# A two-layer hybrid backbone: another order of chunk tiles in the first unit of each down projection

## What was changed

In the first unit of every down projection the work on the two output tiles is interleaved. Tile 0 takes all chunk tiles but the last, tile 1 the first half of the chunk tiles, then tile 0 the last one, then tile 1 the other half. In the loop of the first two chunks this holds for the first unit of both passes. The waits and the matmuls are the same ones; their order is another.

```diff
+            def split_jobs(u, last, free, arrive):
+
+                for t, ks in ((0, range(last - 1)), (1, range(last // 2)), (0, (last - 1,)), (1, range(last // 2, last))):
+                    if 0 in ks:
+                        free(t)
+                    for k in ks:
+                        if t == 0:
+                            arrive(k)
+                        for n, (w, a) in enumerate(((w_hi, g_hi), (w_hi, g_lo), (w_lo, g_hi))):
+                            for th in range(2):
+                                ins = mm(pair[t][:, 512 * th:512 * th + TH], w[:, u % 2, 256 * k + P * t:256 * k + P * t + P],
+                                         a[:, k, TH * th:TH * th + TH], k == 0 and n == 0, k == last - 1 and n == 2)
+                    if last - 1 in ks:
+                        ins.then_inc(job_done, 1)
+
...
                 def square_units(first, k, act):
                     with pe.Fori(0, 2) as i:
...
+                        split_jobs(first, k, lambda t: free_at(t, first), arrive_first)
+                        u = first + 1
+                        arrive_slot[0] = u % 2
+                        for t in range(2):
+                            free_at(t, u)
+                            feature_job(L, u, square_cols(t), t, k, (g_hi, g_lo), lambda kk, t=t: arrive(kk, u, t))
...
-                for u in (U_DOWN[2], U_DOWN[2] + 1):
-                    arrive_slot[0] = u % 2
-                    for t in range(2):
-                        pair_free(L, t, u)
...
+                split_jobs(U_DOWN[2], CHUNKS[2], lambda t: pair_free(L, t, U_DOWN[2]), last_g)
+                u = U_DOWN[2] + 1
+                arrive_slot[0] = u % 2
+                for t in range(2):
+                    pair_free(L, t, u)
...
```

More of the change, by code:

```diff
@@ L1209, in square_units, with free_at, arrive, arrive_first @@
                     with pe.Fori(0, 2) as i:
-                        for s in range(2):
-                            u = first + s
-                            arrive_slot[0] = u % 2
-                            for t in range(2):
[L1214 to L1221, removed]
+                        def free_at(t, u):
+                            pe.wait_ge(a_free if t == 0 else b_free, UNITS * L + 2 * i + u + 1)
+                        def arrive(kk, u, t):
+                            if t == 0 and kk % 4 == 0:
+                                pe.wait_ge(w_split, JOBS * L + 4 * i + 2 * u + kk // 4 + 3)
+                        def arrive_first(kk):
+                            act(kk)
+                            arrive(kk, first, 0)
+                        split_jobs(first, k, lambda t: free_at(t, first), arrive_first)
[4 more added lines that the diff above has]
+                            feature_job(L, u, square_cols(t), t, k, (g_hi, g_lo), lambda kk, t=t: arrive(kk, u, t))
                 def mixed_in(k):
@@ L1323, in _, with last_g, arrive @@
                     first += n
-                for u in (U_DOWN[2], U_DOWN[2] + 1):
-                    arrive_slot[0] = u % 2
-                    for t in range(2):
-                        pair_free(L, t, u)
[L1330 to L1335, removed]
+                def last_g(k):
+                    pe.wait_ge(g_ok, NJ * L + CHUNKS[0] + CHUNKS[1] + k + 2)
+                    if k % 4 == 0:
+                        split_wait(L, 2 * U_DOWN[2] + k // 4 + 1)
+                split_jobs(U_DOWN[2], CHUNKS[2], lambda t: pair_free(L, t, U_DOWN[2]), last_g)
[3 more added lines that the diff above has]
+                    pair_free(L, t, u)
+                    def arrive(k, u=u, t=t):
+                        if t == 0 and k % 4 == 0:
+                            split_wait(L, 2 * u + k // 4 + 1)
+                    feature_job(L, u, square_cols(t), t, CHUNKS[2], (g_hi, g_lo), arrive)
                 units_by_halves(U_DOWN[2] + 2, CHUNKS[2], (g_hi, g_lo), "1", 4)
```

## The computation

```python
def _conv_ffn(h, w_up, conv_w, conv_b, w_down):
    u = h @ w_up
    up = jnp.pad(u, ((0, 0), (1, 1), (0, 0)))
    u = up[:, :-2] * conv_w[0] + up[:, 1:-1] * conv_w[1] + up[:, 2:] * conv_w[2] + conv_b
    gate, val = jnp.split(u, 2, axis=-1)
    return (jax.nn.silu(gate) * val) @ w_down
...
    x = x + g2 * _conv_ffn(h2, w_up, conv_w, conv_b, w_down)
```

## Where the time went without the edit

| what | value |
|---|---|
| median of 3 runs (lowest, highest) | 1741.81 us (1737.2, 1742.0) |
| the profiled execution | 1740.87 us, span 1739.0 us |
| TensorE matmuls busy | 1679.5 us, 97% |
| TensorE weight loads busy | 1532.8 us, 88% |
| VectorE busy | 960.1 us, 55% |
| ScalarE busy | 591.7 us, 34% |
| GpSimd busy | 163.7 us, 9% |
| DMA, mean over the span | 98 GB/s |

### Its profile

One profiled execution on the slowest core, in us unless ns is written; L12 is line 12 of the kernel. 1 busy time (PEld: TensorE's weight loads), 2 busy tenths in 40 slices (PEclk: granted clock), 3 DMA queues, 4 the chain that ended last, 5 costly groups with the idle time before them and its releaser, 6 DMA issues.

```text
span 1739.0 us, 30706 instructions
## 1 busy us (share of the span) xinstructions
PE 1679.5 (97%) x11901; PEld 1532.8 (88%) x11901; DVE 960.1 (55%) x1444; ACT 591.7 (34%) x1062; POOL 163.7 (9%) x140
## 2 busy tenths in 40 slices
PE   6999999999999999999999999999999999999998
PEld 4888885499999999999988888747999999999997
DVE  4324547857654663366563254686676466436654
ACT  5413226426322331233261232552543233213322
POOL 2010007500000000000001000462000000000000
PEclk9999999999999999999998999999999999999999
DMA  9554501023233223222233533102222312222222
GB/s 317 191 180 157 185 2 55 10 95 114 74 127 122 72 75 119 73 73 72 73 126 127 206 126 118 55 1 79 67 63 70 92 52 82 85 73 72 73 73 74
DMA packets 174340, 169.58 MB, mean 98 GB/s; under 512 B 10382, under 2 KB 160996, under 8 KB 173344
## 3 DMA queue, kind: packets, MB, share of 16 engines
q1 hardware_dynamic: 171456, 159.55, 28.8%
q0 software_dynamic: 2784, 8.65, 1.4%
HBM read 159.78 MB, written 8.39 MB: 97 GB/s over the span
## 4 chain that ended last, share of the span: by engine, by line
PE 82%; DVE 8%; DMA 3%; ACT 3%; issue 2%; SPq 1%; DVEq 0%; ACTq 0%; POOLq 0%; POOL 0%
PE psum L561 81%; DMA m_stage<-in_w_mod_dram 2%; DVE mx L2125 1%; SPq L455 1%; ACT w_hi L1398 1%; DMA m_first<-in_w_mod_dram 1%; DMA w_stage<-in_w_in_dram 1%; ACT hf L1701 1%; DVE r_bc L2142 1%; DVE w_lo L1828 1%; DVE cv L2439 0%; DVE cv L2437 0%; SPq L448 0%; DVE nbx L2137 0%; DVE o_raw L2149 0%
## 5 line engine op out<-in xcount | busy, mean ns | idle before, releaser
L561 PE MATMUL psum<-act_hi,w_hi 128*128 128x320 f32 x2048 | 502.3, 315 | 8.6 <-DVE act_lo L2160 4.3
L561 PE MATMUL psum<-act_lo,w_hi 128*128 128x320 f32 x2048 | 492.8, 310 | 0.0
L561 PE MATMUL psum<-act_hi,w_lo 128*128 128x320 f32 x2048 | 492.4, 310 | 0.0
L561 PEld LDWEIGHTS psum<-act_hi,w_hi 128*128 128x128 f32 x2048 | 349.7, 189 | 22.9 <-issue 14.9
L561 PEld LDWEIGHTS psum<-act_hi,w_lo 128*128 128x128 f32 x2048 | 350.8, 189 | 0.0
L561 PEld LDWEIGHTS psum<-act_lo,w_hi 128*128 128x128 f32 x2048 | 350.8, 189 | 0.0
L1398 ACT ACTIVATE w_hi<-w_stage 128x1024 fp32r<-128x1024 f32 x186 | 187.6, 1047 | 195.2 <-PE psum L561 131.6
L1828 DVE TENSOR_TENSOR w_lo<-w_stage,w_hi 128x1024 fp32r<-128x1024 f32 x192 | 227.6, 1222 | 39.1 <-ACT w_hi L1398 33.3
L561 PE MATMUL psum<-g_hi,w_hi 128*128 128x320 f32 x704 | 172.5, 311 | 5.3 <-DVE g_lo L2445 5.3
L561 PE MATMUL psum<-g_hi,w_lo 128*128 128x320 f32 x704 | 171.3, 310 | 0.0
L561 PE MATMUL psum<-g_lo,w_hi 128*128 128x320 f32 x704 | 171.2, 310 | 0.0
(11 more groups left out here) (277 smaller groups left out, 1958.0 us busy)
## 6 DMA issues: line engine op xcount, KB each, us to landing
w_stage<-in_w_up_dram SPq DMA_DIRECT2D x176, 256.0 KB, 3.7
m_stage<-in_w_mod_dram SPq DMA_DIRECT2D x64, 512.0 KB, 4.7
w_stage<-in_w_down_dram SPq DMA_DIRECT2D x80, 256.0 KB, 3.3
w_stage<-in_w_in_dram SPq DMA_DIRECT2D x72, 256.0 KB, 5.6
m_first<-in_w_mod_dram SPq DMA_DIRECT2D x8, 1024.0 KB, 11.2
w_stage<-in_w_out_dram SPq DMA_DIRECT2D x32, 256.0 KB, 3.7
m_next<-in_w_mod_dram POOLq DMA_DIRECT2D x16, 512.0 KB, 5.2
x_keep<-x SPq DMA_DIRECT2D x2, 2560.0 KB, 12.3
```

The source lines that it names most:

```text
L561: return pe.matmul(out, lhs, rhs, start=start, stop=stop, skip_group_check=True)
```

## Timing with the edit

Change in run time: -0.36%.

Over 20 runs each the changed kernel took 1733.05 us in the median (1727.36 to 1738.7), the kernel before 1739.18 us (1733.11 to 1744.43). The ratio is 0.9964 with a 95% interval of 0.9951 to 0.9977: 6.3 us less (0.0036 of 1739.18), somewhere between 4.0 and 8.5 us.

A forecast was written before the change was run, and what follows sets the result against it. The prediction took TensorE, busy for 97% of the span, to bound the kernel. Its terms, 6.6 - 0.1 - 0.2 = 6.3 us of net gain, led to a forecast of 1735.5 us, range 1731.5 to 1740.5.

The forecast's parts named there:

- The bound: Whole kernel: TensorE, busy for 97% of the span, is the limit; only its idle time can be won.
- Which idle time counts: Head of each chunk's down projection: the weight loads' 6.6 us waiting for g_lo is lost, not the matmuls' 5.3 us.
- The cover: First units: 2.6 us more work ahead (six tiles) or 3.5 us (eight); 2.76 us shrinks to about 0.1, four waits vanish.
- The price: Layer 1's six-tile chunk: first output tile's bank free near 1346.3 us, wanted about 1346.4; at worst 0.2 us new waiting.
- The opposite case: First units and loops' later passes: late banks cost 1 us in each of ten units, 4 us slower, 1745.5 us; slower 0.04.
- The sum: Whole kernel: net gain 6.6 - 0.1 - 0.2 = 6.3 us.
- The two small terms: Layer 1's six-tile chunk: about 0.1 us left of the longest wait, at worst 0.2 us new waiting for the bank.

## Looking back

### Why the prediction was right

**The bound.** The prediction took TensorE as the limit and its idle time as all that could be won. That holds: instruction counts and the pitch are unchanged, and the time fell by what stood idle. The cause is shown directly. Five first units of down projections had the wait. From their first weight load to the next unit's first load they took 6.5 us less in sum after the change (69.98 us before, 63.50 after), by traces in which the clock was at its upper level there. When the kernel kept its old order but did not have to wait for the last low-part tile (the first output tile took another chunk tile in its place), it took 0.9964 of the time of before (0.9942 to 0.9987), the same ratio as the change's 0.9964 (0.9951 to 0.9977), and each of those five units took the same time as in the changed kernel to 0.01 us. **The main cause of the 6.3 us is that five waits of TensorE for g_lo, 6.63 us in sum, were filled with matmuls of the second output tile that had to be done anyway.**

**Which idle time counts.** The prediction charged the 6.6 us of the weight loads and not the 5.3 us of the matmuls, since matmuls overlap and their last one still runs when the engine already waits. The total of the change (6.3 us, 4.0 to 8.5) cannot tell the two apart. The five units can: they took 6.5 us less, with 0.2 us of newly late loads in it, so the waits had cost 6.7 us and not 5.3. At the longest, read as 2.76 us from the loads and 2.49 us from the matmuls, the load that had waited came 2.80 us later than the pitch of 0.147 us asks for. The Trainium skill says, in Perfetto Trace Analysis, section Identifying the Most-Contended Engine, that the busy share of matmuls is a poor measure of how close TensorE is to its limit and names that of the weight loads as one to use instead. The page speaks of busy shares; the single stalls of this case agree in kind.

**The cover.** The prediction said that three or four chunk tiles of 0.88 us each would shrink 2.76 us to about 0.1 and hide the other waits. Read after: 0.16 us and nothing. With only one chunk tile ahead of the wait the stalls were 1.87 and 0.26 us, which is 0.88 less than 2.76 and 1.13.

**The price.** The prediction allowed at most 0.2 us for the first output tile's bank coming free late behind VectorE's two w_lo splits. Read after: 0.04 us, in that one chunk. The prediction set the bank's need at 1346.4 us against 1349.0 "now". The 1349.0 is the time at the upper clock level (42 loads after 1342.86); in that trace the load came at 1350.52, because the clock fell in between:

```profile
1350.52 0.33 PEld L561 LDWEIGHTS psum<-g_hi,w_hi 128*128 128x128 f32 x2
```

The forecast does not suffer, since the changed kernel was profiled with the upper level there. The opposite case, 1 us in each of ten units, did not come about: no other load of the down projections is late that was not so before.

**The sum.** 6.6 - 0.1 - 0.2 = 6.3 us was forecast. The ratio gives 6.3 us (4.0 to 8.5), the five units in the traces 6.5 us, and a fit that compares runs at equal granted clock 5.7 us (5.1 to 6.3). The two small terms were each off, 0.16 us for 0.1 and 0.04 us for 0.2, and partly made up for each other. The fit sets the forecast at its upper end, but two sets of runs of the kernel before differ by 0.7 us in the same fit. So the mechanism and its size are confirmed in the trace, while of the whole time the last half microsecond is not. The time itself, 1735.5 forecast and 1733.05 measured, differs by 2.5 us, because the forecast started from 1741.81 us, a median of three runs, and 20 runs put the kernel before at 1739.18 us. The gain was right and the starting point was 2.6 us high.

**What the profile pair alone would have told wrongly.** The profiled executions lie 12.6 us apart. At 1.70 us for each 0.001 of mean granted clock, the 0.004 between them are 6.8 us, and 5.8 us remain.

### What to carry to other kernels

Where a producer's last tile comes just too late for the first consumer, look for work of the consumer that needs only earlier tiles and goes to another accumulator, and put just enough of it ahead of the wait: a chunk tile of 0.88 us shortened the two longest stalls by 0.88 us each, three or four closed all five but for 0.16 us. Check that the first accumulator, which now ends later, is still emptied before it is wanted again, with room for the release: here it was emptied at 1339.70 us and wanted at 1339.84, and the load came at 1339.88, 0.18 us after the emptying. For a gain of a third of a per cent, read the stalls in the trace, which repeat to about 0.01 us, and compare times at equal granted clock, since runs of one kernel spread by 17 us (1731.39 to 1748.66).

### What the runs showed of the hardware that was not expected

The time of this kernel follows the mean granted clock from run to run: 47 runs of before lie between 0.985 and 0.995, and 1748.66 us (0.985) and 1731.39 us (0.995) are the ends of the 35 that ran in the comparisons. The slope of 1.70 us for each 0.001 is close to what the whole span would give (0.001 of 1740 us).

One such loss stands right behind a stall. In the profile of before the clock falls 1 us after the wait of 2.76 us, and in the stretch around it the granted clock is 0.83:

```profile
1343.41 0.34 PEld L561 LDWEIGHTS psum<-g_hi,w_lo 128*128 128x128 f32 x2
...
1344.10 0.60 PEld L561 LDWEIGHTS psum<-g_lo,w_hi 128*128 128x128 f32 x2
1344.63 0.60 PEld L561 LDWEIGHTS psum<-g_hi,w_lo 128*128 128x128 f32 x2
...
1347.29 0.34 PEld L561 LDWEIGHTS psum<-g_lo,w_hi 128*128 128x128 f32 x2
```

```profile
1340.00:1350.00 10.00, 7.51 (x41) 7.24 (x40) 5.12 (x8) 2.63 (x3) 0.00 (x0) 0.83 0.24 79
```

(In the second fence the columns after the stretch are its length, then busy time and count of PE, PEld, DVE, ACT and POOL, then the granted clock, the DMA share and GB/s.) The pitch of two loads goes from 0.29 to 0.53 us for about 3 us, which is the lower of the clock's two levels (1.2 in place of 2.4 GHz), and costs 1.5 us beside the wait (the unit took 14.86 us, and 13.33 us in another execution with the same wait and no fall). In two other executions with the same wait of 2.75 us, the kernel before once more and one with the new order in the third chunk alone, the clock stayed at 1.00 over the like stretch:

```profile
1335.00:1345.00 10.00, 7.51 (x51) 7.27 (x50) 5.59 (x10) 3.43 (x4) 0.00 (x0) 1.00 0.25 79
```

```profile
1340.00:1350.00 10.00, 7.51 (x52) 7.31 (x51) 5.60 (x11) 3.48 (x4) 0.00 (x0) 1.00 0.26 79
```

The Trainium skill describes it so in TensorE: Matmul & The Clock Gate, part The HAM clock gate: a gate passes half of the clock's pulses or all of them, by how busy the engine has been, and when it looks is not tied to the kernel's start. The doubled pitch and one fall in three equal waits agree with that. Whether removing the wait makes such falls rarer on average was not shown: the mean clocks of 0.9908 after and 0.9905 before differ by less than their spread from run to run (0.985 to 0.995).
